# Gate, routing and shared expert of a transformer layer: smaller splits in another order, and other PSUM banks for the shared down products

## What was changed

The splits of the first gate half and of `x1` are cut in parts and take another order; `ple(0)` moves from behind the routing chain into it, ahead of the choice of experts (`dve.max(v8...)`). The shared down products use banks 5 and 6 instead of 2 and 3, and the wait for their last reader moves to the first expert's down products. For the first expert, ScalarE evicts the gathered rows ahead of the second weight split, and the second expert's rows are turned, evicted and split inside the first expert's up products.

```diff
-        UPPERS = ["out 0", "out 1", "gate 0", "x1 012", "x1 3", "rows", "gate 1", "shared up", "shared down"]
-        LOWERS = ["out 0", "out 1a", "out 1b", "pT 0", "pT 1", "gate 0", "x1 012", "x1 3", "rows", "gate 1",
-                  "shared up", "shared down"]
+        UPPERS = ["out 0", "out 1", "gate 0", "x1 0", "x1 12", "x1 3", "rows", "gate 1", "shared up",
+                  "shared down"]
+        LOWERS = ["out 0", "out 1a", "out 1b", "pT 0", "pT 1", "gate 0a", "x1 0", "gate 0b", "x1 12", "rows", "x1 3",
+                  "gate 1", "shared up", "shared down"]
...
-            late_upper_of(x1_h[:, :, 0:3 * P], x1T[:, :, 0:3 * P])
+            late_upper_of(x1_h[:, :, 0:P], x1T[:, :, 0:P])
             x1t_evac(NT - 1)
+            late_upper_of(x1_h[:, :, P:3 * P], x1T[:, :, P:3 * P])
...
-                weights_upper(b, 0, 1)
-                xgt_evac(b, 0, 0)
+                if b:
+                    weights_upper(b, 0, 1)
+                    xgt_evac(b, 0, 0)
+                else:
+                    xgt_evac(b, 0, 0)
+                    weights_upper(b, 0, 1)
 
                 def step(it, r, before, after=2):
+                    if before is None:
+                        xgt_evac(b, 0, 1)
                     gate_sig(b, it, r)
-                    if after >= 1:
+                    if after >= 1 and before is not None:
...
-            late_lower_of("gate 0", pg_l[0], pg_raw[0], pg_h[0])
-            late_lower_of("x1 012", x1_l[:, :, 0:3 * P], x1T[:, :, 0:3 * P], x1_h[:, :, 0:3 * P])
+            late_lower_of("gate 0a", pg_l[0][:, 0:4], pg_raw[0][:, 0:4], pg_h[0][:, 0:4])
+            late_lower_of("x1 0", x1_l[:, :, 0:P], x1T[:, :, 0:P], x1_h[:, :, 0:P])
+            late_lower_of("gate 0b", pg_l[0][:, 4:ND], pg_raw[0][:, 4:ND], pg_h[0][:, 4:ND])
+            late_lower_of("x1 12", x1_l[:, :, P:3 * P], x1T[:, :, P:3 * P], x1_h[:, :, P:3 * P])
+            late_lower_of("rows", ppw_l, ppw, ppw_h)
             late_lower_of("x1 3", x1_l[:, :, 3 * P:T], x1T[:, :, 3 * P:T], x1_h[:, :, 3 * P:T])
-            late_lower_of("rows", ppw_l, ppw, ppw_h)
...
+            dve.wait_ge(residual_in, NT)
+            ple(0)
             for i in range(NT):
                 last = dve.max(v8[:, i, :], m1[:, i, :])
...
-            dve.wait_ge(residual_in, NT)
-            for n in range(NT):
+            for n in range(1, NT):
                 ple(n)
-                if n == 0:
+                if n == 1:
                     late_lower_of("gate 1", pg_l[1], pg_raw[1], pg_h[1])
...
-                    last = dve.tensor_tensor(acc[:, i, cols], acc[:, i, cols], bank[2 + half][:, :], ALU.add)
+                    last = dve.tensor_tensor(acc[:, i, cols], acc[:, i, cols], bank[5 + half][:, :], ALU.add)
...
                     if before is not None:
                         hidden_evac(b, *before)
+                    else:
+                        rows_lower(b, 0, 1)
                     hidden_all(b, it, r)
-                    if after >= 1:
+                    if after >= 1 and before is not None:
...
-                if n in (0, NT - 1, NT):
-                    pe.wait_ge(late_lower, lower_count({0: "x1 012", NT - 1: "x1 3", NT: "gate 1"}[n]))
+                if n in (1, NT - 1, NT):
+                    pe.wait_ge(late_lower, lower_count({1: "x1 12", NT - 1: "x1 3", NT: "gate 1"}[n]))
                 tokens = slice(i * P, (i + 1) * P)
                 products(bank[n % 2][:, :], [lambda k, a=a: a[:, k, tokens] for a in (x1_h, x1_l)],
-                         [lambda k, a=a: a[:, k, :] for a in (pg_h[half], pg_l[half])])
+                         [lambda k, a=a: a[:, k, :] for a in (pg_h[half], pg_l[half])],
+                         ready={0: (late_lower, lower_count("x1 0")), 4: (late_lower, lower_count("gate 0b"))}
+                         if n == 0 else None)
...
-                    last = products(bank[2 + half][:, :], [lambda k, a=a: a[:, i % 2, k, :] for a in (sh_hT_h, sh_hT_l)],
+                    last = products(bank[5 + half][:, :], [lambda k, a=a: a[:, i % 2, k, :] for a in (sh_hT_h, sh_hT_l)],
...
-            pe.wait_ge(sh_used, NT)
...
                     pe.wait_ge(y_out, 2 * n)
+                else:
+                    pe.wait_ge(sh_used, NT)
...
                     if before is not None:
                         hidden_turn(b, *before)
+                    else:
+                        rows_turn(b, 0, 1)
                     up(b, it, r, range(4, ND))
-                    if after:
+                    if after and before is not None:
```

## The program it belongs to

```python
x = layer_norm(ALPHA * x + merged @ w_out[i], ln1_g[i], ln1_b[i])
...
scores = jax.nn.sigmoid((xt @ router_w).astype(jnp.float32))
biased = scores + router_bias.astype(jnp.float32)
# 4 of 8 groups by the sum of their two best, then 8 of the experts left
...
h = jax.nn.silu(xb @ w_gate[e]) * (xb @ w_up[e])      # xb: the tokens of expert e
return (h @ w_down[e]) * wb[:, None].astype(xb.dtype)
...
shared = (jax.nn.silu(xt @ sh_gate) * (xt @ sh_up)) @ sh_down
...
ple = jax.nn.sigmoid(x @ ple_w_gate[i]) * (p[i] @ ple_w_proj[i])
x = layer_norm(ALPHA * x + ffn + ple, ln2_g[i], ln2_b[i])
```

## Where the time went without the edit

| What | Value |
|---|---|
| time, median of 3 (lowest, highest) | 1416.76 us (1415.13, 1417.71) |
| profiled execution, its own time and its span | 1411.93 us, 1410.2 us |
| busy: PE, DVE, ACT | 96%, 63%, 50% |
| the chain that ended last, by engine | PE 84%, DVE 8%, ACT 3% |
| idle of PE before the expert up products (L2022), all 512 | 4.2 us |
| idle of PE before the expert down products (L2046), all 512 | 3.0 us |
| gate turn 0: first product, and its sigmoid | 594.89 us, 603.77 us |
| sigmoids of turns 1, 2, 3 | 610.57, 620.20, 627.00 us |
| first expert up product | 702.39 us |
| DMA in the expert stage | 9 tenths busy or more, 352 to 380 GB/s in most slices |

### Profiler output for the unedited kernel

How to read it: one execution, slowest core, us unless ns; L and a number is a source line. 1 busy time by engine, 2 the same in 40 slices (tenths; PEclk the granted TensorE clock), 3 DMA queues, 4 the chain that set the end, 5 groups by cost and what they waited for, 6 DMA issues and landing times.

```text
span 1410.2 us, 18903 instructions
## 1 busy us (share of the span) xinstructions
PE 1349.3 (96%) x6581; PEld 987.6 (70%) x6581; DVE 891.1 (63%) x1491; ACT 701.9 (50%) x1054; POOL 324.9 (23%) x204
## 2 busy tenths in 40 slices
PE   7999999999999999899999999999999999999994
PEld 5778777667776588778767777777777777777741
DVE  3343565555666667777766767676767676767646
ACT  4453455445554741513156565656565656565510
POOL 1000000000000000001123434343434343434570
PEclk9999999999999999999999999999999999999997
DMA  9621112213331726413499999999999999999793
GB/s 307 188 84 60 61 61 68 83 53 104 99 105 23 240 97 227 154 61 151 173 341 380 362 372 356 371 363 369 360 375 354 368 352 365 355 372 355 284 371 117
DMA packets 106639, 329.25 MB, mean 233 GB/s; under 512 B 17936, under 2 KB 57424, under 8 KB 82000
## 3 DMA queue, kind: packets, MB, share of 16 engines
q1 hardware_dynamic: 79600, 269.37, 50.7%
q0 software_dynamic: 25472, 58.76, 12.2%
q10 hardware_dynamic: 1504, 0.30, 0.1%
HBM read 317.89 MB, written 44.04 MB: 257 GB/s over the span
## 4 chain that ended last, share of the span: by engine, by line
PE 84%; DVE 8%; ACT 3%; issue 2%; DMA 1%; POOL 1%; ACTq 0%; DVEq 0%; POOLq 0%
PE bank L2046 15%; PE bank L1679 10%; PE bank L1681 9%; PE bank L1680 9%; PE bank L2024 8%; PE bank L2022 8%; PE bank L2023 8%; PE bank L1957 4%; PE bank L1750 3%; PE bank L1769 2%; PE bank L1786 2%; PE bank L1840 2%; ACT floats L904 1%; DVE small L1199 1%; DVE floats L1192 1%
## 5 line engine op out<-in xcount | busy, mean ns | idle before, releaser
L1402 DVE TENSOR_TENSOR halves<-floats,halves 128x4096 fp32r<-128x4096 f32 x64 | 283.2, 4425 | 152.4 <-ACT halves L1028 152.4
L735 POOL DMA_INDIRECT y_rows<-floats,small x64 | 204.3, 3192 | 339.6 <-ACT floats L1072 311.3
L2022 PE MATMUL bank<-halves,halves 128*128 128x512 f32 x512 | 231.8, 453 | 4.2 <-DVE floats L1542 2.5
L2046 PE MATMUL bank<-floats,floats 128*128 128x512 f32 x512 | 232.2, 597 | 3.0 <-DVE floats L1576 3.0
L1028 ACT ACTIVATE halves<-floats 128x4096 fp32r<-128x4096 f32 x64 | 231.7, 3621 | 0.0
L1679 PE MATMUL bank<-halves,halves 128*128 128x512 f32 (+3 forms) x584 | 218.8, 375 | 4.6 <-DVE halves L1142 1.7
L1681 PE MATMUL bank<-halves,halves 128*128 128x512 f32 (+3 forms) x584 | 214.2, 367 | 0.0
L1680 PE MATMUL bank<-halves,halves 128*128 128x512 f32 (+3 forms) x584 | 214.0, 366 | 0.0
L2024 PE MATMUL bank<-halves,halves 128*128 128x512 f32 x512 | 201.7, 394 | 0.0
L2023 PE MATMUL bank<-halves,halves 128*128 128x512 f32 x512 | 200.0, 391 | 0.0
L2046 PEld LDWEIGHTS bank<-floats,floats 128*128 128x128 f32 x512 | 93.2, 192 | 96.0 <-issue 92.6
(11 more groups left out here) (254 smaller groups left out, 1913.0 us busy)
## 6 DMA issues: line engine op xcount, KB each, us to landing
floats<-in_exp_w_gate_dram SPq DMA_DIRECT2D x64, 1024.0 KB, 5.3
floats<-in_exp_w_up_dram SPq DMA_DIRECT2D x64, 1024.0 KB, 8.0
floats<-in_exp_w_down_dram SPq DMA_DIRECT2D x64, 1024.0 KB
floats<-in_w_in_dram SPq DMA_DIRECT2D x24, 1024.0 KB, 5.5
floats<-in_nsa_w_k_dram SPq DMA_DIRECT2D x4, 1024.0 KB, 13.5
floats<-in_nsa_w_v_dram SPq DMA_DIRECT2D x4, 1024.0 KB, 9.9
gate_rows<-floats POOLq DMA_DIRECT2D x16, 256.0 KB, 3.6
floats<-gate_rows SPq DMA_DIRECT2D x4, 1024.0 KB, 20.4
```

The costliest lines, as they stand in the source:

```text
L735: pool.indirect_dma_start(y_dram, bass.IndirectOffsetOnAxis(ap=idyr[0:CAP, r:r + 1], axis=0), y[0:CAP, r % 2, :], None, bounds_check=last_ ...
L1402: dve.tensor_tensor(gu_lower(r), gu_raw(r), gu_upper(r), ALU.subtract).then_inc(e_lower, 1)
L2022: mm(dst, xgh[:, r % 2, k, :], wh[:, :, k, :], start=(k == 0), stop=False)
L2046: last = mm(bank[5 + half][:, :], hT[:, r % 2, k, :], dn[:, k, 512 * half:512 * half + 512], start=(k == 0), stop=(k == NF - 1))
```

## Expected

TensorE was taken to bound the kernel, so time saved ahead of the expert loop should reach the end: 4.7 + 2.5 + 1.3 = 8.5 us, giving 1408.3 us, between 1405.3 and 1412.3, with a 0.92 chance of faster.

## On the chip

Faster: a run takes 0.71% less time than it did.

The changed kernel takes 1405.13 us (median of 4 runs, 1402.46 to 1407.81) against 1416.76 us before (median of 4, 1415.13 to 1417.71): ratio 0.9929, interval 0.9913 to 0.9945. The profiled execution took 1405.6 us and spans 1403.9 us. So the change is faster by 0.55 to 0.87%, or 7.8 to 12.3 us. The median lies 0.2 us under the low end of the forecast range.

The account below looks back on a forecast made before the run.

Parts of the forecast that it names:

- the gate term: Between layer norm and gate turn 3: shorter TensorE waits for splits and the first gate-row update keep 4.7 us.
- the entry terms: Expert loop entry: TensorE's wait at the first up product saves 2.5 us, the second expert's wait 1.3 of 1.7 us.
- turn 3 waits for the second update: Gate turns: the second gate-row update ends only at about 614.8 us, and turn 3 must wait for it.
- the earlier start of turn 0: Gate turn 0 needs only two smaller VectorE splits at its start, so it begins at about 590.5 instead of 594.9 us.
- with some clock lost at that wait: At turn 3's wait for the second update some TensorE clock is lost, leaving 4.7 us of the first part.
- the end of the second update: VectorE, second gate-row update: ends at about 614.8 us, the routing chain gaining one update and starting some 0.4 us later.
- the four splits in the 11.0 us row: VectorE before gate turn 0: TensorE's second wait, 2.9 us, was read as waiting for four splits, 11.0 us in one row.
- the forecast that it would reach it later: Gate turn 0: the "rows" split comes about as late as before, but the turn reaches it later than its gate products.
- The rival: Expert loop: DMA over 90% busy, lead given back, about 1416.5 us; chance 0.06 for a time within 0.2%.

## Looking back

### Why the prediction was right, and where it missed

The forecast was faster by 8.5 us, to 1408.3 us, from 4.7 us at the gate turns, 2.5 us at the first expert and 1.3 us at the second. Measured were 1405.13 against 1416.76 us, a ratio of 0.9929 (0.9913 to 0.9945), so 7.8 to 12.3 us. The main cause lies in the gate turns: turn 2 no longer stands at the end of VectorE's list of splits and routing, turn 3 does, so one more turn is done under a list that is hardly longer, 5.4 us. Behind it two waits at the entry of the expert loop are shortened, 3.0 us net. Together they make 8.3 us where the first trace of each kernel leaves the loop, counted from the last square root of the first layer norm (746.42 against 754.76 us). That the sum of 8.5 us lies so near is partly luck: the gate term was 0.7 us too small and the entry terms together 0.8 us too large (3.8 forecast, 3.0 measured).

- **The gate turns, forecast 4.7 us, were 5.4.** The step "turn 3 waits for the second update" held: it waited 1.7 us. So did the earlier start of turn 0: its first product came 9.00 us behind the square root instead of 13.26. The chain of the profile shows what sets the gain: before and after it runs through VectorE's list of splits, routing and updates, which is 1.43 us longer after the change. Before, turn 2 waited at its end; now turn 3 does, so one turn of 6.80 us more is done under it, and 6.80 - 1.43 = 5.37 us.
- **Neither part of the change at the gate turns does this alone.** With the first gate-row update put back behind the routing, and the smaller splits and the new loop entry kept, turn 7, the last, came 1.44 us later than before, and the ratio of the times to the kernel before was 0.9997 (0.9984 to 1.0010). With the old splits, and the early update and the new entry kept, it came 3.02 us sooner (ratio 0.9960). Both together gave 5.37 us. TensorE's saved waits don't add up, because VectorE's list stands behind them.
- **Two steps failed there, and made the term 0.7 us too small.** One is "with some clock lost at that wait": none was lost, behind the 1.7 us wait the clock stayed at full. That was 0.3 us of the forecast, which without it had 5.0 (turn 3 from 619.8 to 614.8 us). The other is the end of the second update, forecast at 614.8 us: it came at 615.25, and at 614.4 once the later square root of that execution (0.85 us) is taken off, as the routing chain started only 0.13 us later and not 0.4. A reading was wrong as well, without an effect on the sum: turn 0 of the kernel before waited for the second of the four splits in the 11.0 us row and not for all four, as its start at 594.89 us, ahead of their end at 598.09, shows.
- **A clock that the forecast did not name is that of turn 0.** Behind the waits of 2.1 and 2.9 us the kernel before ran the start of turn 0 at half clock, the changed one ran it at full. Windows of the kernel before, then of the kernel after (window, us, PE busy and instructions, granted clock, DMA share, GB/s; the last two stand around the 1.7 us wait of turn 3):

```profile
590.00:600.00 10.00, 7.12 (x31) 0.66 0.69 244
```

```profile
590.00:600.00 10.00, 9.12 (x46) 1.00 0.75 256
...
606.00:616.00 10.00, 8.25 (x35) 1.00 0.00 1
616.00:622.00 6.00, 6.00 (x28) 1.00 0.00 0
```

  Turn 0 came to its sigmoid 8.88 us after its first product (594.89 to 603.77) where an undisturbed turn takes 6.80, 2.1 us more. Starting it earlier also removed those 2.1 us. It also makes the gate products end before the "rows" split (that of the weights of `p`), so that turn 0 waits 0.8 us for it, contrary to the forecast that it would reach it later. Turn 3 waits 1.7 us for VectorE all the same, so the 0.8 us cost nothing, and by an estimate from these numbers only about 0.4 of the 2.1 us count (2.1 - 1.7).
- **The expert entry, forecast 2.5 + 1.3 us, was 2.6 + 1.3 us, less 0.9.** The first expert's first up product came 42.06 us behind turn 7's sigmoid instead of 44.66, and the second expert's followed after 7.07 instead of 8.33 us. The forecast left out that the first down products would then stand and wait for VectorE, 1.4 instead of 0.6 us. With the banks, the eviction order and the earlier row turn all put back the time was 1410.82 us against 1405.81 us for the changed kernel. With the banks alone put back the loop was left 1.7 us later.
- **The forecast left out the clock at that entry.** Behind the 2.5 us wait it fell to half in one of two traces of the kernel before, and in the one trace with only the entry put back, at about 1.6 us each time. In the two traces of the changed kernel, which doesn't wait there, it stayed at full. So the lead at the end of the loop is 8.3 us against one trace of the kernel before and 9.9 against the other; the forecast took one execution's clock for that of all. This goes the way in which the median, 11.6 us faster, misses the forecast range's low end of 1405.3 us. How often the clock falls there was not counted, so that it explains this miss is likely and not shown.
- **The rival was that the loop, busy with transfers, gives the lead back.** It doesn't: in all eight traces the loop takes 614.46 to 614.50 us from the first eviction of expert rows to the third last, at 10.07 us an expert.

What stays open is a rest of some 2 us in the times. For the change itself the medians differ by 11.6 us, and by 9.4 when both kernels were timed again, where the traces give 8.3 to 9.9. The two first traced executions as wholes differ by only 6.3 us (spans of 1410.2 and 1403.9 us), since the changed kernel's came 0.85 us later to the square root and took 1.1 us longer behind the loop, both outside the changed code; and the one of the kernel before, at 1411.93 us, was faster than any of its four timed runs.

Of the variants, with the early update put back the median is 8.9 us over the changed kernel where the trace leaves the loop 6.8 us later, and with the old splits 4.7 where it is 2.4. The end of the kernel, from the third last eviction to the first statistics of the last layer norm, lasts 51.3 to 53.1 us in the traces, and 52.48 and 51.45 us in the two of the same changed kernel, so single traces can't place that rest. A hint, not shown to be the cause: in 26 timed runs of the kernel before the fastest had a mean granted clock of 0.992 (1411.49 us) and the slowest 0.984 (1420.3 us), and these two variants were traced at 0.990 and 0.991, while their timed runs had 0.988 and 0.989 on average.

### What to carry to other kernels

When one engine waits several times for another, look up in the chain of waits whether the other engine's list is the longer one: then ask how much work fits under that list and at which item of it the waiter must stop, instead of adding up the waits. Here the splits cut in parts let turn 0 start 4.3 us earlier, and that paid nothing until the update that held turn 2 came earlier too. And price a wait of TensorE with the clock behind it, from more than one trace.

### What the runs showed of the hardware

Behind a wait of 2.5 us at the expert entry TensorE's granted clock fell to half, 1.2 GHz, in two of the three traces that have this wait, and stayed at full, 2.4 GHz, in the third; the same instructions ran ahead of it, with a 0.6 us wait some 5 us earlier in each. The fall cost about 1.6 us. The Trainium skill's page "TensorE: Matmul & The Clock Gate" (section "Part 1: The HAM clock gate") says that the clock has two states, 1.2 and 2.4 GHz, and is set by a monitor that runs on its own beat and does not start anew with the kernel. The traces agree with that: granted shares of 0.50 and 1.00, and a clock that falls behind the same wait in one execution of the kernel before and not in another.

Two traces of the same changed kernel reach the square root ahead of the changed stretch at 582.48 and 584.91 us. Those 2.4 us did not all reach the time: the two executions took 1405.6 and 1407.06 us.
